# The RWKV-7 recursion of a streaming encoder step: the inverse in column halves, and the next body's first steps issued inside the state part of the body ahead

## The chip, the cores and the metric

The kernel runs as one program on the 8 cores of one Trainium2 chip. No core talks to another: each computes its own 128 rows of the output. The metric is the device time of the slowest core, in microseconds (us). A core has TensorE (PE, matrix products; PEld is its loading of stationary operands), VectorE (DVE), ScalarE (ACT), GpSimd (POOL) and SyncE (SP, which issues all DMAs here). Each engine works through its own list of instructions in the order in which the program gives them, and the lists meet only at semaphores.

## The reference, cut to what matters

A two-layer encoder step is computed for a prompt of 512 frames and for 8 running streams of 16 new frames. Layer 0 is a feed-forward half, a mixer of two groups of 8 heads (forgetting attention and RWKV-7), and a feed-forward half; layer 1 has a gated spatial mixer in place of the attention. The change touches the mixer of layer 0 alone:

```python
def step(s, inp):                       # RWKV-7, per head, 64 x 64 state
    r_t, w_t, k_t, v_t, a_t, b_t = inp
    sa = jnp.einsum('bhij,bhj->bhi', s, a_t)
    s = s * w_t[:, :, None, :] + sa[..., :, None] * b_t[:, :, None, :] + v_t[..., :, None] * k_t[:, :, None, :]
    return s, jnp.einsum('bhij,bhj->bhi', s, r_t)

def fox_block(q, k, v, cq, ck, qpos, kpos):     # forgetting attention
    s = jnp.einsum('bqhd,bkhd->bhqk', q, k) * (HEAD_DIM ** -0.5)
    bias = jnp.swapaxes(cq, 1, 2)[..., :, None] - jnp.swapaxes(ck, 1, 2)[..., None, :]
    p = jax.nn.softmax(jnp.where(kpos[None, :] <= qpos[:, None], s + bias, -jnp.inf), axis=-1)
    return jnp.einsum('bhqk,bkhd->bqhd', p, v)
```

The `c` in the bias is the running sum of the log forget values.

## The kernel before

Every float32 weight matrix is read in panels of 128 x 2048 (1 MB). SP loads a panel into a raw slot, ACT writes its rounded part `w_hi` (L405), DVE the rest `w_lo` (L419), and PE forms each product as three (`three`, L443): high by high, high by low, low by high. In the mixer two raw slots and two hi/lo slots alternate, so a panel's load waits for the split of the panel two before it, and its split waits until PE is done with that panel.

The recursion goes over four tiles of 128 rows ("bodies" X = 0 to 3, the last is the core's own), each as two chunks of 64 rows for 8 heads. For each head and chunk a 64 x 64 unit triangular matrix is inverted by doubling: a pair `q_inv` and its transposed `t_inv`, grown in levels 2 to 6. A level is: products `y1` (L1652), read out of PSUM by ACT (L1869), then products `tn` (L1661) and `qn` (L1670), which DVE adds to `t_inv` (L1998) and `q_inv` (L2003). `y1`, `tn` and `qn` are each 16 products of 64 x 64 by 64 columns. `tn` is formed at levels 2 to 5, `qn` at 2 to 6. GpSimd makes each level's mask product `lt` (L1561, L1564).

Ahead of the levels, a body masks its Gram products (`gram_b`, `gram_k`, both L1542; the masks are `gb`, L1485, and `gk`, L2073), makes the unit matrix (`q_first`, `q_unit`) and turns it (`q_turn`, L1613, read by ACT at L1925). It also turns four operands to token rows (L1629, read by ACT at L1865). After the levels comes the state part: `U`, `W`, `KV`, then for each chunk `WS` (L1723), its copy `u` (L1873, L2007), `BU` (L1733) and the state update (L2013, L2015). Inside each body the elementwise work of the next tile is done too: two low-rank products (`lora_wa`, L1528 and L1529), tanh, scan, exponentials, and in the end `abar`, `bhat` (L1471 to L1480) and `gram_b`.

Beside the recursion the other mixer work is issued at sixteen numbered points of each body by a table, `BESIDE`, one list for each of PE, ACT and DVE: the forget logits `f`, the columns `k` and `q`, the values `v`, the receptance columns `r`, `forget_sums`, the attention of four head pairs (`scores`, `turn`, `outputs`) and of two streams, and the splits of panels 7 to 16. The numbers come from a planner that orders this work by its costs and due times.

In the kernel before, body X opens with `q_turn`, `gram_k` and two turns, in this order, and `lora_wa` waits for the copies of the last turns, since they share PSUM banks 4 and 5. `gram_b` of the next body stands between `WS0` and `BU0`. The `q` columns are four tiles of 24 products of 128 columns each. The attention bias is one float32 product for each head, `ident` row by `c8` (L1262).

Of the kernel before, what the change touches and what calls it, by code (L numbers as in the profile page):

```python
# [36 lines left out]
TT = 4  # L37
# [3 lines left out]
GAIN_ROWS = 48  # L41
STREAM_ROWS = slice(96, 112)
# [22 lines left out]
def columns(table):  # L65
    at, out = 0, {}
    for name, n in table.items():
# [14 lines left out]
        q_unit+""".split(),  # L82
    "main": """gk0 gk1 tn2 qn2 kkr+ sig_g+! tn3 qn3 e+ row_mask+! scan+ tn4 qn4 floor+ ka+ kmod+ tn5 qn5 rbar+! khat+
        p_end+ qn6 kk+ abar+ kka+ bhat+ bonus+! u0 gb0+ sadd0 s0 gb1+ u1 q_first+ q_unit+ sadd1 s1
        inject_a+!""".split(),
    "last": """gk0 gk1 tn2 qn2 tn3 qn3 tn4 qn4 tn5 qn5 qn6 u0 sadd0 s0 out_a inject_b u1 sadd1 s1 yc0 yg0 yc1 yg1 yn0 y0 yn1 y1 lo0
        lo1""".split(),
}
RW_ACT = {
    "first": "tanh_w+ kk_sq+ sig_w+ sig_a+ p+ p_inv+ log+ inverse+".split(),  # L90
    "main": """tanh_w+ tanh_g+! t_first b_tok k_tok y12 v_tok a_tok sig_w+ sig_a+ G y13 kk_sq+ y14 p+ p_inv+ y15 log+
        y16 inverse+ gate+! W u0 u1""".split(),
    "last": """t_first b_tok k_tok y12 v_tok a_tok G y13 y14 y15 y16 W u0 u1 yt0 y_sq0 yt1 y_log0 y_inverse0 y_sq1
# [3 lines left out]
    "first": "lora_wa+ norm+ gram_b+".split(),  # L97
    "main": """q_turn gram_k turn_b turn_k y12 turn_v turn_a lora_wa+ tn2 qn2 G y13 tn3 qn3 y14 norm+ tn4 qn4 y15 tn5
        qn5 y16 bonus+! qn6 lora_g+! U W KV WS0 gram_b+ BU0 WS1 BU1""".split(),
    "last": """q_turn gram_k turn_b turn_k y12 turn_v turn_a tn2 qn2 G y13 tn3 qn3 y14 tn4 qn4 y15 tn5 qn5 y16 qn6  # L100
# [16 lines left out]
        k.2.3; 6: k.3.0 k.3.1 k.3.2; 7: k.3.3 q.0; 9: q.1; 10: q.2; 11: q.3; 13: v.0.0 v.0.1; 14: v.0.2  # L117
        v.0.3 v.1.0; 15: v.1.1 v.1.2 v.1.3; 16: v.2.0 v.2.1 v.2.2 v.2.3 v.3.0 v.3.1; 17: v.3.2 v.3.3; 20:
        forget_sums; 21: r.0; 22: r.1; 23: r.2; 24: r.3; 25: scores.0; 28: turn.0; 29: outputs.0; 31:
# [4 lines left out]
    "act": """2: f_functions; 3: k.0 split.7; 5: k.2; 6: split.8; 8: q.0; 10: split.9; 11: q.2; 12: split.10; 14:  # L124
        v.0; 16: v.2; 17: split.11; 19: split.12; 22: r.0; 23: r.1; 24: r.2; 25: r.3 split.13; 26:
        exponentials.0 split.14; 28: turned.0 kept.0; 32: exponentials.1; 35: turned.1; 37: kept.1
        exponentials.2; 40: turned.2; 43: kept.2; 44: exponentials.3; 47: turned.3; 49: kept.3; 50:
        cache_sums; 53: stream_exponentials.0 split.15; 54: stream_turned.0; 57: stream_exponentials.1
        stream_turned.1; 62: fox_hi; 64: split.16""",
    "dve": """0: f_rows; 1: f_logits; 3: logf; 5: k.1; 6: split.7; 7: k.3; 9: split.8; 10: q.1; 11: split.9; 12:  # L130
        q.3; 13: split.10; 16: v.1; 19: v.3 split.11; 21: forget_sums r.0 split.12; 22: r.1; 23: r.2; 25:
        r.3 masked.0; 26: normalised.0; 27: split.13; 28: turned.0; 31: masked.1; 32: normalised.1 split.14;
        34: turned.1; 37: masked.2; 38: normalised.2; 41: turned.2; 44: masked.3; 45: normalised.3; 47:
        turned.3; 53: stream_minimum.0; 54: stream_inverse.0; 56: stream_scaled.0 stream_blend.0 split.15;
        57: stream_minimum.1 stream_inverse.1; 61: stream_scaled.1 stream_blend.1 fox_lo; 65: split.16""",
}


def plan_beside():
    plan = {}  # L140
    for engine, text in BESIDE.items():
        plan[engine] = {}
        for entry in text.split(";"):
            point, names = entry.split(":")
            plan[engine][int(point)] = [(name.split(".")[0], *(int(n) for n in name.split(".")[1:]))
                                        for name in names.split()]
    return plan, 66
# [5 lines left out]
def body_steps(steps, body):  # L153

    for name in steps["first" if body < 0 else "main" if body < OWN else "last"]:
        tile = body + name.count("+")
        if "!" not in name or tile == OWN:
            yield name.rstrip("+!"), tile
# [15 lines left out]
def program(nc, io, ctx):  # L174
# [46 lines left out]
    with ExitStack() as even:  # L221
# [15 lines left out]
        lora_wa, lora_g = eb("lora_wa", [P, FOXW]), eb("lora_g", [P, FOXW])  # L237
        out_a, r_own = eb("out_a", [P, 256]), eb("r_own", [P, 4, P])
# [8 lines left out]
        c8 = eb("c8", [P, TOK])  # L247
        fox = eb("fox", [P, 4, P])
        q_blocks = eb("q_blocks", [P, NS, 4, 32])
# [73 lines left out]
    s_c, s_c8, s_store = sem("forget_sums"), sem("forget_sums_read"), sem("stored")  # L323
    s_sc, s_bs, s_ex, s_rs, s_nd, s_pt, s_pta, s_ptd, s_o, s_fox = (sem("prompt_" + n) for n in (
# [8 lines left out]
    s_mhi, s_mlo = sem("fox_hi_done"), sem("fox_lo_done")  # L333
# [145 lines left out]
    def pool_gain_rows(pool):  # L479
# [4 lines left out]
        pool.tensor_tensor(select[:, 0:16], ident[:, 0:16], ident[:, 32:48], ALU.add).then_inc(s_gsel, 1)  # L484
        pool.wait_ge(s_grow, GAIN_LOADS)
# [574 lines left out]
    def pe_beside(pe, point):  # L1060
        for what, *n in PLAN["pe"].get(point, ()):
# [20 lines left out]
            elif what == "q":  # L1082
                c = n[0] % 2
                pe_columns(pe, Q_PANEL + n[0] // 2, c, OWN_AT, Q_USES + n[0] // 2, s_mm if c else s_pm)
            elif what == "r":
# [3 lines left out]
                if n[0] == 1:  # L1089
                    pe.wait_ge(s_c8, 1)  # L1090
# [29 lines left out]
    def act_beside(act, upto, point):  # L1120
        for what, *n in PLAN["act"].get(point, ()):
            if what == "split":
                upto(E0 + n[0])
            elif what == "f_functions":
# [5 lines left out]
                act.activation(f_tmp[:, :, :], f_tmp[:, :, :], ACT.Ln, bias=1.0).then_inc(s_fa, 1)  # L1130
            elif what == "k":
# [36 lines left out]
    def dve_beside(dve, upto, point):  # L1168
        for what, *n in PLAN["dve"].get(point, ()):
            if what == "split":  # L1170
                upto(E0 + n[0])
            elif what == "f_rows":
                dve.wait_ge(s_fmm, 1)
                dve.wait_ge(s_qb0, 2)
# [6 lines left out]
            elif what == "logf":  # L1181
# [3 lines left out]
                                         op0=ALU.min, op1=ALU.subtract).then_inc(s_logf, 1)  # L1185
            elif what == "k":
                wait_columns(dve, K_PANEL + n[0] // 2, 1, 0)
                dve.tensor_copy(kT[:, n[0], :], ps[:, 7, :]).then_inc(s_ev[1], 1)
            elif what == "q":
                wait_columns(dve, Q_PANEL + n[0] // 2, 1, 0)  # L1190
                dve.tensor_scalar(q_own[:, n[0], :], ps[:, 7, 0:P], Q_SCALE, None, ALU.mult).then_inc(s_ev[1], 1)
# [38 lines left out]

    def pe_values(pe, t, quarter):
# [18 lines left out]
    def pe_scores(pe, n):  # L1250
        for h in range(2):
            rows = slice(64 * h, 64 * h + 64)
            if n == 0:
                pe.wait_ge(s_ev[h], 11)
                pe.wait_ge(s_c8, 1)
# [5 lines left out]
        for h in range(2):  # L1261
            pe.matmul(ps[:, 6 + h, :], ident[:, 2 * n + h:2 * n + h + 1].broadcast_to([P, P]), c8[:, :],  # L1262
# [43 lines left out]
    def pool_streams(pool):  # L1306
# [3 lines left out]
        pool.memset(c8[:, :], 0.0).then_inc(s_qb0, 1)  # L1310
# [93 lines left out]
    def other(h, c):  # L1404
        return c ^ h
# [9 lines left out]

    def each_head():
# [20 lines left out]
    def dve_scan(dve, X, step):  # L1437
# [1360 lines left out]
```

## Time and the profile before

| | us |
|---|---|
| median of 3 runs | 1069.82 (1068.56 to 1069.84) |
| profiled execution | 1070.16 |
| its span, first to last instruction of the slowest core (core 6) | 1068.4 |
| spans of the eight cores | 1059.0 to 1068.4 |
| PE busy, share of the span | 1015.5, 95% |
| DVE busy | 605.1, 57% |
| ACT busy | 508.9, 48% |
| DMA, share of 16 engines | 49% |

The profile is of core 6, so the kernel's time is its span and 1.8 us around it. The span falls into the first feed-forward half (to about 378 us), the mixer (to about 690 us; its recursion runs from 449 us) and the rest, which streams 111 panels. Body 0 runs from 449 to 524 us, body 1 to 585, body 2 to 633, body 3 to about 680.

### The profile page before, as it was taken

The numbers are of one execution on the slowest core, as the hardware profiler recorded it, in microseconds if no ns is written. First come the engines' busy times: TensorE is split into PE (matmuls) and PEld (weight loads), VectorE is DVE, ScalarE is ACT, GpSimd is POOL, SyncE is SP. The second block draws the span as 40 slices with busy tenths as digits, with TensorE's granted clock in tenths as the row PEclk, the third lists the DMA queues.
The fourth block names the chain that finished last, engine by engine and source line by source line (L and its number), as shares of the span: only waits on it lengthen the run. The fifth ranks groups of instructions, "written<-read, shape, count | busy, mean of one in ns | idle before, by whom it ended". The sixth has DMA issues, their size and how long they took to land.

```text
span 1068.4 us, 17513 instructions; the slowest of 8 cores (1059.0 to 1068.4 us)
## 1 busy us (share of the span) xinstructions
PE 1015.5 (95%) x7598; PEld 827.8 (77%) x7598; DVE 605.1 (57%) x651; ACT 508.9 (48%) x584; POOL 83.9 (8%) x98
## 2 busy tenths in 40 slices
PE   6999999999999989999998898899999999979997
PEld 5888888888888788778876676688878878758875
DVE  4332333323121364735356763589888888767885
ACT  5232323223121443543254533567777777566773
POOL 0000000000000120110131322010001000101000
PEclk8999999999999989999999999899999999998999
DMA  6324232222223243212224104479999999857992
GB/s 217 118 79 138 79 116 81 105 93 87 110 82 116 79 140 111 80 41 80 80 81 141 41 3 145 170 262 327 346 347 327 347 345 342 301 189 282 332 343 114
DMA packets 28091, 182.16 MB, mean 171 GB/s; under 512 B 4151, under 2 KB 4935, under 8 KB 6894
## 3 DMA queue, kind: packets, MB, share of 16 engines
q1 hardware_dynamic: 28014, 181.04, 49.3%
q8 instruction: 60, 0.98, 0.4%
q14 instruction: 17, 0.14, 0.0%
HBM read 179.17 MB, written 1.86 MB: 169 GB/s over the span
## 4 chain that ended last, share of the span: by engine, by line
PE 83%; DVE 7%; ACT 4%; DMA 3%; issue 3%; SPq 0%; POOL 0%; DVEq 0%; ACTq 0%
PE ps L443 66%; DVE w_lo L419 3%; DMA raw<-in_panels 2%; PE ps L1670 2%; ACT w_hi L405 1%; PE ps L453 1%; DMA act_memory<-in_panels 1%; PE ps L1652 1%; PE ps L706 1%; PE ps L1661 1%; PE ps L1262 1%; PE ps L2230 1%; PE ps L456 1%; PE ps L1733 1%; PE ps L1629 0%
## 5 line engine op out<-in xcount | busy, mean ns | idle before, releaser
L419 DVE TENSOR_TENSOR w_lo<-raw,w_hi 128x2048 fp32r<-128x2048 f32 x85 | 196.4, 2316 | 124.2 <-ACT w_hi L405 124.2
L405 ACT ACTIVATE w_hi<-raw 128x2048 fp32r<-128x2048 f32 x86 | 163.9, 1913 | 196.7 <-PE ps L443 194.7
L443 PE MATMUL ps<-act_hi,w_hi 128*128 128x512 f32 (+3 forms) x536 | 199.8, 373 | 5.1 <-DVE act_lo L596 5.1
L443 PE MATMUL ps<-act_lo,w_hi 128*128 128x512 f32 (+3 forms) x536 | 197.2, 368 | 0.0
L443 PE MATMUL ps<-act_hi,w_lo 128*128 128x512 f32 (+3 forms) x536 | 197.1, 368 | 0.0
L419 DVE TENSOR_TENSOR w_lo<-act_memory,w_hi 128x2048 fp32r<-128x2048 f32 x56 | 126.8, 2288 | 18.3 <-ACT w_hi L405 18.3
L443 PEld LDWEIGHTS ps<-act_hi,w_hi 128*128 128x128 f32 x536 | 103.1, 192 | 22.8 <-issue 6.1
L443 PEld LDWEIGHTS ps<-act_lo,w_hi 128*128 128x128 f32 x536 | 103.2, 192 | 16.8 <-issue 0.7
L443 PEld LDWEIGHTS ps<-act_hi,w_lo 128*128 128x128 f32 x536 | 103.1, 192 | 16.2
L443 PE MATMUL ps<-w_hi,m_hi 128*128 128x512 f32 x272 | 110.3, 405 | 1.6 <-DVE w_lo L419 1.6
L443 PE MATMUL ps<-w_hi,m_lo 128*128 128x512 f32 x272 | 107.7, 396 | 0.0
L443 PE MATMUL ps<-w_lo,m_hi 128*128 128x512 f32 x272 | 107.4, 395 | 0.0
L405 ACT ACTIVATE w_hi<-act_memory 128x2048 fp32r<-128x2048 f32 x56 | 105.6, 1912 | 2.9 <-DMA act_memory<-in_panels 2.4
L856 DVE TENSOR_TENSOR silu_hid<-silu_hid,ps 128x512 f32<-128x512 f32 x22 | 15.1, 688 | 130.3 <-PE ps L443 130.3
L443 PE MATMUL ps<-w_hi,hid_hi 128*128 128x512 f32 x176 | 68.8, 391 | 1.6 <-DVE w_lo L419 1.6
L443 PE MATMUL ps<-w_hi,hid_lo 128*128 128x512 f32 x176 | 68.5, 389 | 0.0
L443 PE MATMUL ps<-w_lo,hid_hi 128*128 128x512 f32 x176 | 68.5, 389 | 0.0
L443 PEld LDWEIGHTS ps<-w_hi,m_hi 128*128 128x128 f32 x272 | 51.4, 189 | 13.6 <-DVE w_lo L419 2.2
L443 PEld LDWEIGHTS ps<-w_hi,m_lo 128*128 128x128 f32 x272 | 51.4, 189 | 11.8
L443 PEld LDWEIGHTS ps<-w_lo,m_hi 128*128 128x128 f32 x272 | 51.6, 190 | 10.3
L443 PE MATMUL ps<-w_hi,ht_hi 128*128 128x512 f32 x132 | 53.5, 405 | 1.0 <-DVE w_lo L419 1.0
L443 PE MATMUL ps<-w_hi,ht_lo 128*128 128x512 f32 x132 | 52.0, 394 | 0.0
(342 smaller groups left out, 1480.9 us busy)
## 6 DMA issues: line engine op xcount, KB each, us to landing
raw<-in_panels SPq DMA_DIRECT2D x87, 1024.0 KB, 5.8
act_memory<-in_panels SPq DMA_DIRECT2D x56, 1024.0 KB, 9.9
x<-in_panels SPq DMA_DIRECT2D x18, 1024.0 KB, 9.7
x<-in_x SPq DMA_DIRECT2D x4, 512.0 KB, 7.6
k_cache<-in_k_cache SPq DMA_DIRECT2D x2, 1024.0 KB, 6.3
v_cache<-in_v_cache SPq DMA_DIRECT2D x2, 1024.0 KB, 7.8
consts<-in_consts SPq DMA_DIRECT2D x1, 928.0 KB, 6.1
g_post<-in_norm_g SPq DMA_DIRECT2D x1, 512.0 KB, 13.3
```

The source lines that it names most:

```text
L405: act.activation(hi[slot][:, :], raw_slots[raw_slot(i)], ACT.Copy).then_inc(s_hi, 1)
L419: dve.tensor_tensor(lo[slot][:, :], raw_slots[raw_slot(i)], hi[slot][:, :].bitcast(F32), ALU.subtract).then_inc(s_lo, 1)
L443: mm = pe.matmul(out, left[a], right[b], start=(first and n == 0), stop=(last and n == 2))
L453: pe.matmul(out, left(b)[0], right(b)[n], start=(first and b == n == 0), stop=False)
L456: mm = pe.matmul(out, left(b)[1], right(b)[0], start=False, stop=(last and b == 3))
L706: mm = pe.matmul(ps[:, 6 + half, k * P:(k + 1) * P], yp[:, at:at + P], scales[:, :], start=False, stop=True, skip_group_check=True)
L856: dve.tensor_tensor(hid[:, j % 2, :], silu[:, j % 2, :], ps[:, j % 2 * 4 + 2, :], ALU.mult).then_inc(s_hid, 1)
L1262: pe.matmul(ps[:, 6 + h, :], ident[:, 2 * n + h:2 * n + h + 1].broadcast_to([P, P]), c8[:, :], start=False, stop=True).then_inc(s_sc, 1)
L1652: mm = pe.matmul(ps[part(c), h, part(j)], lt[rows, part(hh)], t_inv[rows, part(hh)], start=True, stop=True)
L1661: mm = pe.matmul(ps[part(other(h, c)), 1 + h, part(4 + j)], q_inv[part(c), part(hh)], y1[part(c), part(hh)], start=True, stop=True)
L1670: mm = pe.matmul(ps[part(c), 3, part(hh)], y1[part(c), part(hh)], q_inv[part(c), part(hh)], start=True, stop=True)
L1733: mm = pe.matmul(ps[part(h), 4 + c, part(j)], b_tok[part(c), head(j, h)], u_tok[part(c), part(hh)], start=False, stop=(j == 3), skip_group ...
```

## The change

The inverse's products are no longer formed over all columns. At level `lv` only one half of the columns of `t_inv` and `q_inv` changes, in alternate groups of 2^(lv-1); the products `tn` and `qn` now have 32 moving columns instead of 64, taken in such groups, and DVE's two adds cover 128 x 256 elements instead of 128 x 512:

```diff
+    def level_half(a, lv, side):
+        return a.rearrange("p (n s w) -> p n s w", s=2, w=2 ** (lv - 1))[:, :, side, :]
     def pe_qn(pe, X, step, lv):
-                mm = pe.matmul(ps[part(c), 3, part(hh)], y1[part(c), part(hh)], q_inv[part(c), part(hh)],
-                               start=True, stop=True)
+                mm = pe.matmul(ps[part(c), 3, 32 * hh:32 * hh + 32], y1[part(c), part(hh)],
+                               level_half(q_inv[part(c), part(hh)], lv, Q_SIDE), start=True, stop=True)
     def dve_qn(dve, X, step, lv):
-        step(dve.tensor_tensor(q_inv, q_inv, ps[:, 3, :], ALU.add), f"qn{lv}", X)
+        Q = level_half(q_inv, lv, Q_SIDE)
+        step(dve.tensor_tensor(Q, Q, ps[:, 3, 0:2 * P].rearrange("p (n w) -> p n w", w=2 ** (lv - 1)), ALU.add),
+             f"qn{lv}", X)
```

The next body's Gram masks, unit turn, first level and `gram_k` move into the body ahead of it. The order of PE's steps in bodies 0 to 2 becomes the second list; `+` marks a step of the next tile, `!` one that is there for the last tile only, `?` one that is there for all but the last:

```diff
-    "main": """q_turn gram_k turn_b turn_k y12 turn_v turn_a lora_wa+ tn2 qn2 G y13 tn3 qn3 y14 norm+ tn4 qn4 y15 tn5
-        qn5 y16 bonus+! qn6 lora_g+! U W KV WS0 gram_b+ BU0 WS1 BU1""".split(),
+    "main": """tn2 qn2 lora_w+ lora_a+ y13 tn3 qn3 y14 norm+ tn4 qn4 turn_b turn_k y15 tn5 qn5 turn_v turn_a y16
+        G bonus+! qn6 lora_g+! gram_b+? U W gram_b+! KV WS0 q_turn+ BU0 y12+ WS1 gram_k+ BU1""".split(),
```

DVE and ACT follow: `abar` and `bhat` of the next tile stand ahead of `qn6`, the masks `gb` and the unit matrix ahead of `u0`, `gk` after `u1`; ACT reads the next unit turn and the next `y12` between `u0` and `u1`. `gram_b` of tiles 1 to 3 now writes banks 4 and 5, and `KV`, which takes these banks after it, waits for its masks:

```diff
     def pe_KV(pe, X, step):
         pe.wait_ge(s_rwa, A["G", X])
         if X < OWN:
-            pe.wait_ge(s_rwd, V["floor", X + 1])
+            pe.wait_ge(s_rwd, V["gb1", X + 1])
```

`lora_wa` is split in two, each half waiting for a state update two bodies back. Three more things are in the diff. The queries of the own tile are formed with the tokens as the stationary operand, in one product chain of 512 columns, and then turned:

```diff
-                c = n[0] % 2
-                pe_columns(pe, Q_PANEL + n[0] // 2, c, OWN_AT, Q_USES + n[0] // 2, s_mm if c else s_pm)
+                pe_queries(pe, *n)
+            elif what == "q_turn":
...
+                for t in range(4):
+                    mm = pe.transpose(ps[:, 7, t * P:(t + 1) * P], q_tok[:, t * P:(t + 1) * P], ident[:, :])
...
+    def pe_queries(pe, quarter):
...
+        for k in (2 * quarter, 2 * quarter + 1):
+            mm = three(pe, ps[:, 6, :], [a[:, k, OWN_AT:TOK] for a in acts], [a[:, k % 4, :] for a in blocks(i)],
+                       k == 0, k == KD - 1)
```

The forget sums are kept as a rounded part and the rest, in rows 0 to 7 and 32 to 39 of one tile (ACT writes the first, DVE the second), so that the bias product takes operands of the same kind as the panels' products:

```diff
-            pe.matmul(ps[:, 6 + h, :], ident[:, 2 * n + h:2 * n + h + 1].broadcast_to([P, P]), c8[:, :],
+            row = 2 * n + h
+            pe.matmul(ps[:, 6 + h, :], select[:, row:row + 1].broadcast_to([P, P]), sums[:, :],
                       start=False, stop=True).then_inc(s_sc, 1)
```

The table `BESIDE` is written anew (the last of the three in the diff counts; the first part of PE's list is shown). `f` now stands ahead of body 0's levels:

```diff
-    "pe": """0: f; 1: f_turn; 2: k.0.0 k.0.1 k.0.2; 3: k.0.3 k.1.0 k.1.1; 4: k.1.2 k.1.3 k.2.0; 5: k.2.1 k.2.2
-        k.2.3; 6: k.3.0 k.3.1 k.3.2; 7: k.3.3 q.0; 9: q.1; 10: q.2; 11: q.3; 13: v.0.0 v.0.1; 14: v.0.2
-        v.0.3 v.1.0; 15: v.1.1 v.1.2 v.1.3; 16: v.2.0 v.2.1 v.2.2 v.2.3 v.3.0 v.3.1; 17: v.3.2 v.3.3; 20:
+    "pe": """1: f; 2: f_turn; 3: k.0.0 k.0.1 k.0.2; 5: k.0.3 k.1.0 k.1.1 k.1.2 k.1.3 k.2.0; 8: k.2.1 k.2.2 k.2.3
+        k.3.0 k.3.1 k.3.2 k.3.3; 9: q.0; 10: q.1 q.2 q.3; 13: q_turn v.0.0 v.0.1 v.0.2; 14: v.0.3 v.1.0
+        v.1.1 v.1.2 v.1.3 v.2.0 v.2.1 v.2.2 v.2.3 v.3.0 v.3.1; 17: v.3.2 v.3.3; 19: forget_sums; 21: r.0
```

DVE's and ACT's lists put the splits of panels 8 and 9 at point 10, ahead of the masks `gb` of body 1.

## Rows read from the trace of the kernel before

**Rows 1.** Windows of core 6: span, busy us of each engine, PEclk, DMA share, GB/s.

```profile
449.00:524.00 75.00, 73.65 (x1041) 59.36 (x1039) 35.43 (x50) 30.23 (x47) 13.70 (x19) 1.00 0.20 72
524.00:585.00 61.00, 55.49 (x963) 44.02 (x962) 32.66 (x64) 27.29 (x46) 10.39 (x12) 1.00 0.30 97
585.00:633.00 48.00, 40.70 (x924) 32.20 (x922) 34.87 (x62) 21.46 (x47) 14.42 (x22) 0.93 0.07 24
633.00:690.00 57.00, 50.04 (x968) 38.86 (x961) 24.69 (x44) 22.06 (x36) 12.46 (x16) 0.91 0.38 136
690.00:1068.00 378.00, 362.17 (x1658) 290.77 (x1656) 309.61 (x245) 266.23 (x245) 14.90 (x10) 0.98 0.87 299
```

**Rows 2.** What PE waited for, 449 to 640 us: total us, times, longest.

```profile
PE ps L1528 <- ACT g_pre L1865: 3.7, 3, 2.0
PE ps L1661 <- ACT x L1869: 2.7, 3, 1.0
PE ps L1733 <- DVE x L2007: 1.9, 2, 1.3
PE ps L1723 <- DVE state L2015: 1.1, 1, 1.1
```

**Rows 3.** Chain that ended last, pieces in order of time: start, us, what.

```profile
464.16 4.30 PE ps L443 x18
...
501.85 2.83 PE ps L443 x24
...
568.62 1.91 PE ps L1262 x4
...
586.57 0.60 PE ps L1629 x4
587.19 1.09 ACT g_post L1865 x2
...
593.20 1.06 PE ps L1661 x32
```

**Rows 4.** Timeline, PE: starts of small products.

```profile
459.77 0.27 PE L1528 MATMUL ps<-tanh_w,lora_wa 64*128 64x128 f32 x1
...
459.88 0.27 PE L1528 MATMUL ps<-tanh_w,lora_wa 64*128 64x128 f32 x1
...
460.68 0.32 PEld L1073 LDWEIGHTS ps<-ident,c 8*128 8x128 f32 x4
...
541.10 0.70 PE L1661 MATMUL ps<-x 64*64 64x64 f32 x32
541.62 1.10 PE L1670 MATMUL ps<-x 64*64 64x64 f32 x32
542.55 1.04 PE L1679 MATMUL ps<-g_pre,gK 64*64 64x64 f32 x30
```

**Rows 5.** The four turns of the logits by source line: ns of one, min/median/max.

```profile
L1073 PEld LDWEIGHTS ps<-ident,c x4: 133/136/137, 460.7 to 460.9; 8*128 8x128 f32 x4
```

**Rows 6.** Groups by line, 449 to 690 us: records, busy us, mean ns, idle before.

```profile
L1670 PE MATMUL ps<-x 64*64 64x64 f32 x640 | 22.9, 221 | 0.0
...
L2003 DVE TENSOR_TENSOR x<-x,ps 128x512 f32<-128x512 f32 x20 | 13.7, 686 | 5.0 <-PE ps L1670 5.0
...
L1869 ACT ACTIVATE x<-ps 128x512 f32<-128x512 f32 x20 | 11.9, 595 | 37.2 <-PE ps L1652 37.1
L1661 PE MATMUL ps<-x 64*64 64x64 f32 x512 | 11.6, 230 | 3.5 <-ACT x L1869 3.5
```

**Rows 7.** Timeline, ACT and DVE in bodies 0 and 1: readers and splits.

```profile
511.45 0.42 DVE L2013 TENSOR_TENSOR state<-state,ps 128x256 f32<-128x256 f32 x1 [0.34 <-PE ps L1733]
...
512.59 2.28 DVE L419 TENSOR_TENSOR w_lo<-raw,w_hi 128x2048 fp32r<-128x2048 f32 x1
...
525.38 0.76 DVE L2073 TENSOR_TENSOR gK<-ps,consts 128x256 f32<-128x256 f32 x2 [4.06 <-PE ps L1542]
...
541.71 1.91 ACT L405 ACTIVATE w_hi<-raw 128x2048 fp32r<-128x2048 f32 x1
```

More of the change, by code:

```diff
@@ L96 @@
 RW_PE = {
-    "first": "lora_wa+ norm+ gram_b+".split(),
-    "main": """q_turn gram_k turn_b turn_k y12 turn_v turn_a lora_wa+ tn2 qn2 G y13 tn3 qn3 y14 norm+ tn4 qn4 y15 tn5
-        qn5 y16 bonus+! qn6 lora_g+! U W KV WS0 gram_b+ BU0 WS1 BU1""".split(),
-    "last": """q_turn gram_k turn_b turn_k y12 turn_v turn_a tn2 qn2 G y13 tn3 qn3 y14 tn4 qn4 y15 tn5 qn5 y16 qn6
+    "first": "lora_w+ lora_a+ norm+ gram_b+ q_turn+ y12+ gram_k+".split(),
+    "main": """tn2 qn2 lora_w+ lora_a+ y13 tn3 qn3 y14 norm+ tn4 qn4 turn_b turn_k y15 tn5 qn5 turn_v turn_a y16
+        G bonus+! qn6 lora_g+! gram_b+? U W gram_b+! KV WS0 q_turn+ BU0 y12+ WS1 gram_k+ BU1""".split(),
+    "last": """tn2 qn2 y13 tn3 qn3 y14 tn4 qn4 turn_b turn_k y15 tn5 qn5 turn_v turn_a y16 G qn6
         U W KV WS0 YB0 BU0 WS1 YB1 YA0 BU1 mean0 YA1 var0 mean1 var1""".split(),
@@ L130 @@
[L130 to L133, printed above, removed]
+        exponentials.2; 40: turned.2; 43: kept.2; 44: exponentials.3; 47: turned.3 kept.3; 50: cache_sums;
@@ L156, in body_steps @@
         tile = body + name.count("+")
-        if "!" not in name or tile == OWN:
-            yield name.rstrip("+!"), tile
+        if ("!" not in name or tile == OWN) and ("?" not in name or tile != OWN):
+            yield name.rstrip("+!?"), tile
 def step_counts(steps):
@@ L246, in program @@
         q_own = eb("q_own", [P, 4, P])
-        c8 = eb("c8", [P, TOK])
+        with ExitStack() as rows:
+            c8 = sb("c8", [P, TOK], F32, rows)
+        sums = eb("sums", [P, TOK], F32R)
         fox = eb("fox", [P, 4, P])
+        q_tok = fox[:, :, :].rearrange("p j t -> p (j t)")
         q_blocks = eb("q_blocks", [P, NS, 4, 32])
@@ L1497, in act_sigmoid @@
     def act_sigmoid(act, X, step, i):
-        act.wait_ge(s_rwe, E["lora_wa", X])
+        act.wait_ge(s_rwe, E[("lora_w", "lora_a")[i], X])
         for j in range(4):
@@ L1651, in pe_y1 @@
                 rows = part(other(h, c))
-                mm = pe.matmul(ps[part(c), h, part(j)], lt[rows, part(hh)], t_inv[rows, part(hh)], start=True, stop=True)
+                mm = pe.matmul(ps[part(c), bank + h, part(j)], lt[rows, part(hh)], t_inv[rows, part(hh)],
+                               start=True, stop=True)
         step(mm, f"y1{lv}", X)
@@ L1835, in pe_mixer @@
                 pe_YA(pe, X, step, 0)
+            if more:
+                pe_gram_k(pe, X + 1, step)
             pe_beside(pe, point + 14)
```

407 lines of the change are left out of this document (266 added, 141 removed).

## The prediction

> **What bounds the kernel now.** I read the windows first, by body [rows 1]. In body 0 PE is busy for 73.65 of 75.0 us and in body 1 for 55.49 of 61.0, so there a microsecond of PE work that goes is nearly a microsecond of time. In body 2 it is 40.70 of 48.0, and DVE is busy for 34.87 of them: there the hand-overs between the engines count as much as the work. After the mixer PE is busy for 362 of 378 us with the DMA queues at 0.87; the loads of that stretch wait for slots that the mixer sets free, so I let the stretch move as a whole with the mixer's end.
>
> Next I read what PE waited for between 449 and 640 us [rows 2]. No wait is long. The largest, 3.7 us in three, is the opening of a body: `lora_wa` cannot start until ACT has copied the turned operands. The next is the wait of `tn` for ACT's copy of `y1`, 0.9 us each time, and all its waits come to 3.5 [rows 6]. Two more, 1.9 and 1.1 us, lie in the state part, where PE has nothing to put between `WS`, `u`, `BU` and the new state.
>
> Then the chain of waits in order of time [rows 3]: it runs through PE for nearly all of bodies 0 and 1, and at the opening of body 2, from 585 us on, it leaves PE after the turns at 587.19 for ACT's copies and exponentials, until `tn2` starts at 593.20.
>
> **The change part by part.** The sum is made against the profiled execution, 1070.2 us, which lies 0.3 above the median of the runs.
>
> *Queries.* Before, four tiles of 24 products with 128 columns take 2.83 us each [rows 3], 11.3 in all. After, there are 24 products of 512 columns. Eighteen of that kind took 4.30 us, 0.239 each [rows 3], so 5.7, and four turns of 128 columns, which took 0.60 at a body's opening [rows 3]. Saved: 11.3 - 6.3 = 5.0. It lies in body 0, where PE is the bound, and I take it whole. The copies go from four small ones to one on ACT and one on DVE, and both engines have more than half of body 0 free.
>
> *Attention bias.* Two products for a head pair take 1.91 us [rows 3], and the chain passes through such a pair four times. As products of the panels' kind they take 2 x 0.239 = 0.48. Saved: 4 x 1.43 = 5.7. The forget sums have 40 rows instead of 8 with the same moving columns, which I cost at nothing on PE. The additional DVE step (about 0.7) is hidden behind `r.0`, 24 products like those of a query tile (2.8) that don't wait for it; without that cover it would cost those 0.7.
>
> *Half-wide products.* The records count two for each product, 32 for a set: 640 for `qn` and 512 for `tn` [rows 6], so 20 and 16 sets. From start to start a `tn` set takes 0.52 us and a `qn` set 0.93 [rows 4]. The number of products and of loaded operands stays; only the moving columns halve. Lower bound of the gain: zero. Four products with 8 columns follow each other with about 62 ns between their loads (0.32 less the 0.136 of one load, by 3) [rows 4, 5], as slowly as a 64-column one in its quarter of the array (`tn`: 0.52 / 8 = 65 ns). Upper bound: half of each set, 16 x 0.26 + 20 x 0.465 = 13.5. In `qn`, which uses two quarters, a record takes 0.93 / 16 = 58 ns, and with 128 columns (`lora_wa`) 110 ns [rows 4]; these two lie on a line that gives 32 ns at 32 columns. The 8-column case loads 128-column operands and here they have 64, so the line is nearer. I take three fifths of the upper bound, 8.0.
>
> Here a rule speaks against the change. The Trainium skill, page "TensorEngine Tiling (Array Packing)", section "Instruction Overhead", says that each matmul has an overhead of about 60 cycles, so that a matmul with one moving column takes as long as one with 60. By it 32 columns would cost what 64 do, and this term would be zero; the trace agrees for 8 columns against `tn` and does not for `qn` against 128 columns.
>
> *Half-wide adds.* DVE's 36 adds take 0.69 us each [rows 6]; one over 256 elements takes 0.42 [rows 7]. That is 9.7 us of DVE work (the upper bound), but DVE waits for PE far more than the reverse. Only some adds end a wait of PE, most of all `qn6`. I take 1.5; the lower bound is zero, if the alternate groups of two elements at level 2 are read more slowly.
>
> *Opening of a body.* With the unit turn, `y12` and `gram_k` done in the body ahead, `tn2` can start as soon as `BU1` has been issued. The 3.7 us of waiting at `lora_wa` go [rows 2]. The three moved steps (about 0.6 each) fill the state part's waits, 1.9 + 1.1 [rows 2]: 3.0 more. Together 6.7; at best also the rest of the opening's ACT pieces, 2 more; at worst 2, if the turns meet the same copies later.
>
> *What is added.* In body 0 `f` now stands ahead of the levels and the `k` columns cannot come before its logits, so the first levels have nothing beside them. What is late then: `tn2` after the two masks of `gram_k`, 0.8 [rows 7]; `tn3` and `tn4` after ACT's copies, 0.7 each with the hand-over [rows 6]; `norm` behind the sigmoid, a table load and a square on ACT, about 1 by my estimate. In the state part, between `WS0` and `BU0`, 0.8. `KV` waits for `gb1` of the next tile, which stands behind the splits of panels 8 and 9 on DVE (1.91 on ACT and 2.28 on DVE each) [rows 7]; PE has the queries' products meanwhile, so I count 1.0. Body 1's first levels cost another 1.0. Sum: 6.0, between 2 and 12. Behind `KV` on PE stand `WS0`, the unit turn and all values' products, so what it waits for, they wait for.
>
> *Discount.* About half of the bias and the products, 6.9 us, falls into bodies 2 and 3, where PE was idle for 15% and 12% of the time [rows 1]. I take half of that as turned into waits: 3.5.
>
> Sum: 1070.2 - 5.0 - 5.7 - 8.0 - 1.5 - 6.7 + 6.0 + 3.5 = 1052.8. Predicted: 1053 us, 1.6% less.
>
> **The rivals.**
>
> *The half-wide products cost what the wide ones do.* For it: the 62 ns at 8 columns. Against it: `qn` and `lora_wa` on one line. Time: 1052.8 + 8.0 = 1061. This is the outcome by the page's rule above.
>
> *All of the halves counts and the fillers cover.* The products bring 13.5, nothing is discounted: 1052.8 - 5.5 - 3.5 = 1044. For it: the chain is PE's through all of bodies 0 and 1. Against it: body 2.
>
> *Slower.* The next tile's elementwise chain now stands ahead of this body's own last steps on DVE: four steps of 0.69 ahead of `qn6`, and the masks (0.76) and two more steps of 0.69 ahead of `u0`. If the recursion, and not PE's work, sets the time, each of three bodies pays 2.8 + 2.1 = 4.9, and body 0 pays both splits too, 2 x (1.91 + 2.28) = 8.4: 23 us, of which 1.0 is in the sum. It decides once it passes the gain of 17.4. Time: 1052.8 + 22 = 1075. For it: DVE's 73% in body 2. Against it: `u0` must wait for `W`, its copy and `WS0` in any case (three steps of about 0.6 and their hand-overs, some 2.5 us by my estimate), and DVE can do these steps meanwhile.
>
> *No change.* Everything but the queries turns into waits, because the serial hand-overs of the levels set the length of all four bodies: 5.0 and 6.0 cancel, about 1070. Against it: the busy shares of bodies 0 and 1.
>
> **How the numbers follow.** The likeliest case, 1053 with its own range of 1046 to 1059, has 0.50. The products that cost the same have 0.20, the full gain 0.13, slower 0.10, no change 0.07. The range from 1041 to 1065 holds the first three but for their tails. Two runs of this kernel differ by about 0.2% at most, which is what a measurement can tell: faster by more than that has 0.83, within it 0.07, slower 0.10.
>
> **What would show it.** In the profile after: `tn` and `qn` sets start 0.35 and 0.6 us apart or less (the line), or 0.52 and 0.93 as before (the floor). Queries: 24 products of 512 columns in 5.7 us and a turn. Bias: 0.48 for a pair. No wait of `lora_w` for ACT's copies, and `tn2` right behind `BU1`. New waits: `tn3` and `norm` on ACT in body 0, `KV` on DVE's `gb`. I am wrong if the waits of PE in bodies 0 and 1 grow by more than 15 us in total, if `KV` waits for more than 3 us in each body, if the granted clock in bodies 1 to 3 falls well below the 0.91 to 1.00 of before because PE idles more, or if the mixer ends early and the stretch after it is longer by the same amount.

## The result, and the profile after

The changed kernel takes 1079.59 us (median; 1069.23 to 1131.10), the kernel before beside it 1070.49 (1068.56 to 1074.94). The ratio is 1.0064, 95% interval 1.0043 to 1.0084: slower by 0.6%, where 1.6% less was predicted. Here and below, the ratios leave out executions in which one die was longer than the other by more than 1% at a lower clock, or which were over 1.5% above the fastest.

The spans of the eight cores say more than the time. Before, they lay between 1059.0 and 1068.4 us. After, by core:

```profile
core 0: 1080.9 us, clock 0.970
core 1: 1061.3 us, clock 0.990
core 2: 1057.5 us, clock 0.991
core 3: 1075.5 us, clock 0.977
core 4: 1069.3 us, clock 0.978
core 5: 1057.1 us, clock 0.993
core 6: 1057.3 us, clock 0.989
core 7: 1076.0 us, clock 0.975
```

Four cores got shorter and four longer, and the long ones are those with the lower clock. The kernel's time is that of the slowest core. The windows of [rows 1] for one core of each kind; first core 0, with columns as there:

```profile
449.00:524.00 75.00, 66.29 (x963) 51.74 (x962) 33.98 (x47) 27.98 (x43) 13.85 (x18) 0.95 0.20 72
524.00:585.00 61.00, 57.94 (x642) 48.74 (x640) 20.16 (x42) 18.85 (x34) 7.11 (x6) 0.78 0.12 40
585.00:633.00 48.00, 39.43 (x900) 31.80 (x902) 34.52 (x67) 25.83 (x51) 19.18 (x21) 0.93 0.28 96
```

Then core 5:

```profile
449.00:524.00 75.00, 68.45 (x1012) 53.08 (x1013) 34.96 (x51) 29.28 (x45) 17.40 (x20) 1.00 0.23 72
524.00:585.00 61.00, 54.28 (x964) 44.40 (x962) 31.45 (x63) 28.11 (x48) 16.14 (x19) 1.00 0.30 97
585.00:633.00 48.00, 40.04 (x956) 32.56 (x955) 33.96 (x67) 21.64 (x49) 17.45 (x18) 0.96 0.07 25
```

In body 1 core 0 has a granted clock of 0.78. It is busier there than core 5 (57.94 us against 54.28) and gets through 642 PE records where core 5 does 964. A busy share that rises while the count falls is work at half speed. Finer windows show where that begins. Core 0:

```profile
546.00:548.00 2.00, 1.34 (x20) 0.44 (x12) 1.93 (x4) 2.00 (x2) 1.11 (x2) 1.00 0.03 8
548.00:550.00 2.00, 0.80 (x2) 0.34 (x3) 2.00 (x3) 1.04 (x2) 1.94 (x2) 0.87 0.00 0
550.00:552.00 2.00, 2.00 (x4) 0.48 (x3) 1.25 (x1) 0.00 (x0) 1.83 (x1) 0.50 0.03 8
554.00:556.00 2.00, 0.88 (x27) 0.77 (x24) 1.52 (x4) 0.00 (x0) 0.00 (x0) 1.00 0.67 279
558.00:560.00 2.00, 2.00 (x28) 1.88 (x20) 1.80 (x2) 0.00 (x0) 0.00 (x0) 0.50 0.03 8
560.00:562.00 2.00, 2.00 (x11) 2.00 (x11) 0.00 (x0) 0.00 (x0) 0.00 (x0) 0.50 0.90 283
```

Core 5, which is 3.2 us ahead at the forget sums:

```profile
544.00:546.00 2.00, 0.13 (x1) 0.03 (x1) 1.97 (x4) 1.84 (x2) 1.86 (x3) 1.00 0.01 4
550.00:552.00 2.00, 1.04 (x11) 0.87 (x11) 2.00 (x4) 0.00 (x0) 0.00 (x0) 1.00 0.99 369
560.00:562.00 2.00, 2.00 (x20) 2.00 (x20) 1.96 (x5) 0.15 (x1) 0.00 (x0) 1.00 0.03 8
```

In both cores PE is idle twice between 544 and 556 us, for 1.9 us ahead of the forget sums and for 1.1 us ahead of the turns of `b` and `k`. In core 5 the clock stays at 1.00. In core 0 it falls to 0.50 (1.2 GHz of 2.4), comes back, falls again between 556 and 558 and then stays there for 23.9 us, through the `r` columns, with PE busy: 11 records in 2 us against 20. Cores 3, 4 and 7 do the same; each has one stretch of 23.9 us that begins between 553 and 558. The two waits are of the same length on all eight cores (1.86 to 1.87 and 1.12 us), so their length does not tell which cores lose the clock.

What PE waited for in bodies 0 and 1 of core 5, which answers to [rows 2] (us in total, times, longest):

```profile
PE ps L1738 <- DVE t L1538: 2.2, 2, 1.1
PE ps L1159 <- DVE vtok L1262: 1.9, 1, 1.9
PE ps L1818 <- issue: 1.3, 1, 1.3
PE ps L1761 <- ACT x L2010: 1.2, 2, 0.8
PE ps L1775 <- DVE gK L2159: 0.9, 1, 0.9
PE ps L1775 <- ACT x L2006: 0.8, 1, 0.8
```

The wait for `lora_wa` is gone. New are the forget sums (L1159) behind DVE's copy of the last value tile, 1.9, the turns of `b` and `k` (L1738) behind `floor`, 1.1 in each body, and the first levels.

The products, groups by line as in [rows 6] (records, busy us, mean ns; `tn` is now L1775, `qn` L1784, their adds L2145 and L2152):

```profile
L1784 PE MATMUL ps<-x 64*64 64x32 f32 x640 | 22.7, 220 | 0.0
...
L1775 PE MATMUL ps<-x 64*64 64x32 f32 x512 | 11.0, 221 | 5.3 <-ACT x L2006 4.4 <-DVE gK L2159 0.9
...
L2152 DVE TENSOR_TENSOR x<-x,ps 128x256 f32<-128x256 f32 x20 | 8.4, 419 | 4.5 <-PE ps L1784 4.2
L2145 DVE TENSOR_TENSOR x<-x,ps 128x256 f32<-128x256 f32 x16 | 6.7, 417 | 25.6 <-PE ps L1775 25.5
```

And the starts in the timeline of core 5, beside [rows 4] and [rows 3]:

```profile
540.99 0.67 PE L1775 MATMUL ps<-x 64*64 64x32 f32 x32
541.48 1.04 PE L1784 MATMUL ps<-x 64*64 64x32 f32 x30
...
585.01 0.73 PE L1343 MATMUL ps<-sums,select 128*128 128x512 f32 x2
```

From `tn` to `qn` it is 0.49 us, where 64 columns took 0.52, and `qn` takes 22.7 us in all, where it took 22.9: the narrower products take PE as long as the wide ones did. The bias of a head pair takes 0.73 us of busy time; before, its two products (four records) took 1.91.

### The profile page after: what moved, and what is told of

It reads as the page before. It is cut to its first block, busy times and chain, and to the rows that moved or that the text cites. A ratio compares the mean times of both kernels' runs of the same rounds, so it can differ in the third digit from the quotient of the medians.

```text
span 1080.9 us, 17375 instructions; the slowest of 8 cores (1057.1 to 1080.9 us)
## 1 busy us (share of the span) xinstructions
PE 1018.5 (94%) x7522; PEld 830.3 (77%) x7522; DVE 598.2 (55%) x652; ACT 509.2 (47%) x584; POOL 92.9 (9%) x99
## 3 DMA queue, kind: packets, MB, share of 16 engines
HBM read 179.17 MB, written 1.86 MB: 167 GB/s over the span
## 4 chain that ended last, share of the span: by engine, by line
PE 83%; DVE 7%; ACT 4%; issue 4%; DMA 1%; POOL 0%; SPq 0%; DVEq 0%; ACTq 0%
PE ps L496 68%; DVE w_lo L472 2%; ACT w_hi L458 1%; PE ps L506 1%; PE ps L1784 1%; PE ps L761 1%; DMA raw<-in_panels 1%; PE ps L1761 1%; PE ps L1738 1%; PE ps L1775 1%; PE ps L2388 1%; PE ps L509 1%; PE ps L563 1%; PE ps L747 1%; PE ps L1382 0%
## 5 line engine op out<-in xcount | busy, mean ns | idle before, releaser
L496 PE MATMUL ps<-act_hi,w_hi 128*128 128x512 f32 (+2 forms) x504 | 192.1, 381 | 4.8 <-DVE act_lo L651 4.4
L496 PE MATMUL ps<-act_lo,w_hi 128*128 128x512 f32 (+2 forms) x504 | 190.7, 378 | 0.0
L496 PE MATMUL ps<-act_hi,w_lo 128*128 128x512 f32 (+2 forms) x504 | 190.5, 378 | 0.0
L496 PEld LDWEIGHTS ps<-act_hi,w_hi 128*128 128x128 f32 x504 | 99.1, 197 | 22.8 <-issue 5.0
L496 PEld LDWEIGHTS ps<-act_lo,w_hi 128*128 128x128 f32 x504 | 99.3, 197 | 16.3 <-issue 0.2
L496 PEld LDWEIGHTS ps<-act_hi,w_lo 128*128 128x128 f32 x504 | 99.1, 197 | 16.4
## 6 DMA issues: line engine op xcount, KB each, us to landing
g_post<-in_norm_g SPq DMA_DIRECT2D x1, 512.0 KB, 12.7
```

Of the source, the lines that this page charges most:

```text
L496: mm = pe.matmul(out, left[a], right[b], start=(first and n == 0), stop=(last and n == 2))
```

## The experiments

Two numbers sum up each kernel below: the time from the first `KV` product of body 0 to that of body 1, read from the timeline of each core, and how many of the 8 cores had a stretch of over 12 us at half clock between 540 and 600 us, counted in windows of 1 us. The time is the median of all runs; the ratio is to the runs of the kernel before on the same chip, whose medians were 1070.2 to 1071.7 us.

| kernel | `KV` to `KV`, us | cores with the stretch | time, us | ratio to before (95%) |
|---|---|---|---|---|
| before | 67.8 to 67.9 | 0 | 1070.49 | |
| changed | 67.1 to 67.2 (4 cores), 79.9 to 85.3 (4) | 4 | 1079.59 | 1.0064 (1.0043 to 1.0084) |
| changed, second trace | 67.1 to 67.2 (7), 79.9 (1) | 1 | 1072.92, one run | |
| side plan of before | 84.8 to 87.1 | 8 | 1103.19 | 1.0306 (1.0281 to 1.0331) |
| fill in body 1 | 69.6 to 69.7 | 0 | 1078.17 | 1.0043 (1.0022 to 1.0065) |
| full width | 67.9 to 68.0 | 0 | 1077.99 | 1.0019 (0.9981 to 1.0057) |
| before with halves alone | 67.4 to 67.8 | 0 | 1072.25 | 1.0017 (0.9999 to 1.0036) |
| splits later | 74.6 to 81.2 | 8 | 1081.53 | 1.0100 (1.0072 to 1.0129) |
| values spread | 66.4 to 66.5 | 0 | 1071.29 | 1.0001 (0.9968 to 1.0033) |
| before with two gaps | 85.0 to 89.7 | 8 | 1093.68 | 1.0229 (1.0177 to 1.0281) |
| gaps, filled in part | 82.6 to 88.2 | 8 | 1089.16 | 1.0170 (1.0155 to 1.0184) |
| gaps, filled whole | 76.4 to 76.5 | 0 | 1074.31 | 1.0043 (1.0017 to 1.0069) |
| values spread and fill | 65.9 to 66.4 | 0 | 1067.56 | 0.9967 (0.9954 to 0.9980) |
| the same, `f` in parts | 65.9 to 67.8 | 0 | 1067.19 | 0.9960 (0.9944 to 0.9975) |
| values spread, full width | 67.0 to 67.1 | 0 | 1069.05 | 0.9982 (0.9963 to 1.0001) |

My theory after the first trace: the new order leaves PE with little to do at about 545 us, and where the clock then falls, the dense `r` columns run at half of it. Rival 1: the new waits alone cost the time. Rival 2: the half-wide products do.

**The gaps, on the kernel before.** This is the test of cause: does idle time alone, with nothing else changed, bring the loss? Two waits were put into body 1 of the kernel before, ahead of the forget sums and of `r.1`:

```diff
+                if X == 1 and lv < 5:
+                    pe.wait_ge(s_rwd, V["scan" if lv == 3 else "kmod", X + 1])
                 pe_beside(pe, point + 2 * lv - 2)
```

> The kernel before with two waits added in body 1 and nothing else: PE waits for DVE's scan of the next tile ahead of the forget sums, and for its kmod ahead of r.1, some 2 us each, so that it idles where its side work stood ready. Theory (the clock): some cores get a long half-clock stretch behind these gaps; those cores lose 10 to 18 us, 1078 to 1088. Rival 1 (a wait costs its own length): 2 to 5 us more than before on every core, no half-clock stretch of over 10 us in body 1, 1072 to 1076.

Measured: 1093.68, above both. What PE waited for in core 0, and its windows:

```profile
PE ps L443 <- DVE t L1455: 4.8, 1, 4.8
PE ps L1099 <- DVE junk L1444: 3.6, 1, 3.6
```

```profile
546.00:550.00 4.00, 3.11 (x5) 0.65 (x6) 0.84 (x1) 0.00 (x0) 0.00 (x0) 0.57 0.51 217
562.00:566.00 4.00, 4.00 (x21) 4.00 (x20) 0.00 (x0) 0.00 (x0) 0.00 (x0) 0.50 0.09 37
```

The gaps were longer than I had thought, 3.6 and 4.8 us. They come to 8.4, but `KV` to `KV` grew by 17 to 22 us. All 8 cores have a half-clock stretch of 13.6 to 27.3 us behind the second gap. Then the gaps were filled with products of the unit matrix that nobody reads, the waits left in place:

```diff
+                    pe_fill(pe, 0, 10)            # second run: 16 if lv == 3 else 22
                     pe.wait_ge(s_rwd, V["scan" if lv == 3 else "kmod", X + 1])
```

> The kernel before with the same two waits in body 1 as in the gap experiment, and ahead of each of them ten 128-column products of the unit matrix (some 0.2 us each by the fill experiment, so about the length of a gap). The waits stay, only PE has columns to move meanwhile. Theory (the clock): no half-clock stretch of over 10 us in body 1 and the 17 to 22 us that the gaps cost there shrink to the waits themselves, 2 to 6 us: 1072 to 1077 us. Rival 1 (the waits themselves, by what they hold up, cost those 17 to 22 us): as with the gaps, 1088 to 1098.

> The kernel before with the same two waits in body 1, and now 16 and 22 unit-matrix products ahead of them: ten took 2.50 us and left 1.16 and 2.40 us of waiting, 3.59 and 4.83 stood there without any. Sixteen take 3.9 and 22 take 5.4, so nothing is left to wait for. The path from body 0's KV to body 1's KV is as long by its waits as in the gap experiment. Theory (the clock): with no idle stretch left the r columns run at the full clock, this part takes 73 to 78 us instead of the 85 to 90 of both gap runs (67.8 in the kernel before), and the time is 1076 to 1082 us. Rival 1 (the waits themselves cost all of it): 85 to 90 again, 1088 to 1094 us.

Ten products did not decide it. They took 2.50 us and left this in core 0:

```profile
PE ps L443 <- DVE t L1459: 2.4, 1, 2.4
PE ps L1103 <- DVE junk L1448: 1.2, 1, 1.2
```

The stretch stayed on all cores and the expectation of 1072 to 1077 was missed. With 16 and 22 products neither wait is left, and core 0 reads, ahead of the forget sums and in the `r` columns:

```profile
546.00:550.00 4.00, 4.00 (x35) 2.27 (x37) 1.45 (x3) 0.00 (x0) 0.00 (x0) 1.00 0.70 262
558.00:562.00 4.00, 4.00 (x39) 4.00 (x37) 2.46 (x4) 0.00 (x0) 0.00 (x0) 1.00 0.63 217
```

The clock is 1.00, the `r` columns run at 39 records in 4 us where they ran at 21, and `KV` to `KV` takes 76.4 to 76.5 us on every core: the 8.7 more than before are about the length of the two waits. The other 8.5 to 13 us of the gap kernel were clock. This settles rival 1 for these two waits: with the same waits for the same steps, what PE does meanwhile decides. In the changed kernel the cores without the stretch speak against it, since their mixer is shorter than before (below). `KV` to `KV` lies in the 73 to 78 us that the theory gave; the time, 1074.31, lies below its 1076 to 1082.

**The order of the side work.** First I gave the changed kernel the whole table of the kernel before's order:

> The changed kernel with one edit: the work beside the recursion stands where the kernel before had it (six value quarters at the start of body 1's levels, two more behind them, the forget sums one point later), instead of eleven value quarters in the state part of body 0. Theory (the clock): cores that lose time in the changed kernel lose it because PE has little to do at about 545 us and the granted clock then stays at half for 23.9 us; with 6 value quarters (about 1.4 us each) back in that place PE has work there, the long half-clock stretch is gone on all cores, the spans of the eight cores lie within 1% and the time is 1056 to 1064 us. Rival 1 (new serial waits alone set the time): body 1 keeps its length, 1076 to 1084. Rival 2 (the half-wide products make PE look idle): the half-clock stretch stays, 1075 to 1085.

It failed, 1103.19, and for the theory's reason. That table moves `f` and the splits too. PE waited for these in core 0, first from 452 to 458 us:

```profile
PE ps L1106 <- DVE c L1217: 5.4, 1, 5.4
```

Then it waited at the turns (L1716, from 553 to 557 us) and for a split (L474, from 572 to 576):

```profile
PE ps L474 <- DVE w_lo L450: 3.9, 1, 3.9
PE ps L1716 <- DVE t L1516: 3.6, 1, 3.6
```

Around the first all eight cores have 17 to 21 us at half clock, behind the last 23.9. Next only three steps were moved, to take away the 1.9 us of the forget sums:

```diff
-    act: 17: split.11 split.12; 19: forget_sums r.0;     dve: 18: v.3 split.11;
+    act: 17: split.11; 19: forget_sums; 20: split.12 r.0;     dve: 17: v.3; 18: split.11;
```

> The changed kernel with ACT's split of panel 12 moved behind its y14 and token copies, ACT's copy of r.0 behind that, and DVE's copy of the last value tile one point earlier, so that forget_sums no longer waits 1.9 us for that copy. Theory (the clock falls after PE has been thin at about 545 us): the wait goes, the 23.9-us half-clock stretch becomes rarer, undisturbed cores 1 to 2 us shorter, 1068 to 1075 us. Rival 1 (waits alone): 1 to 2 us less than the changed kernel, 1077 to 1079, and the stretch stays on about half of the cores.

It was a miss: 1081.53. The wait moved instead of going. In core 0 PE now waits ahead of the `r` columns:

```profile
PE ps L496 <- DVE sums L1268: 2.6, 1, 2.6
```

With the gap there all 8 cores have a stretch at half clock, of 13.6 to 34.1 us. The third attempt moved work into the thin place:

```diff
-    pe: 14: v.0.3 ... v.2.0 v.2.1 v.2.2 v.2.3 v.3.0 v.3.1; 17: v.3.2 v.3.3; 19: forget_sums;
+    pe: 14: v.0.3 ... v.2.0 v.2.1; 16: v.2.2 v.2.3; 17: v.3.0 v.3.1; 18: v.3.2 v.3.3; 20: forget_sums;
-    act: 14: v.0 v.2; 17: split.11 split.12; 19: forget_sums r.0;
+    act: 14: v.0; 16: v.2; 18: split.11; 20: split.12 forget_sums r.0;
```

> The changed kernel with six of the value quarters moved from the state part of body 0 (where eleven stood in a row) into the first levels of body 1, two at each of three places, and with panels 11 and 12 split and the forget sums made behind them. PE's work is the same. Theory (the clock): PE is dense at 545 us, no core has the 23.9-us half-clock stretch in body 1, the slowest core is near the undisturbed ones, 1062 to 1069 us. Rival 1 (waits alone): body 1 is 2 to 5 us shorter on undisturbed cores, but about half of the cores keep the stretch, 1072 to 1078.

Body 1 did as the theory expected: no core has the stretch, and `KV` to `KV` is 66.4 to 66.5 us on all. The time, 1071.29, was missed: shorter drops of 3 to 10 us are left in bodies 0, 2 and 3 (at 457, 577 to 605, 642 to 680), and the slowest core of the trace (1067.5 us) has four of them.

**Fill.** Unit-matrix products in the changed kernel's body 1 alone, then at the other waits of the spread version:

```diff
+    def pe_fill(pe, bank, n):
+        for _ in range(n):
+            pe.matmul(ps[:, bank, 384:512], ident[:, :], ident[:, :], start=True, stop=True)
```

> The changed kernel with 27 extra 128-column products of the unit matrix in body 1, written to a part of PSUM that nobody reads: 8 ahead of the forget sums, 10 ahead of the turns of b and k, 3 ahead of three of the tn sets. They add work and take no wait away. Theory (the clock): the half-clock stretch of 23.9 us in body 1 becomes rare or goes, 1058 to 1068 us although PE does about 6 us more. Rival 1 (waits alone): as the changed kernel or slower, 1079 to 1086. Rival 2 (half-wide products): the stretch stays, 1079 to 1086.

> The spread version with unit-matrix products put where PE still waited in its trace: 4 ahead of tn2 and 3 ahead of tn3 of body 0, 2 ahead of the norm there, 5 ahead of the turns of b and k in bodies 0 to 2, 5 ahead of tn3 of body 2, 3 and 5 ahead of tn3 and tn5 of body 3. Theory (the clock): the stretches of 7 to 14 half-clock us at 457, 577 to 605 and 642 to 665 us become rarer, the slowest core loses about 25 instead of 42 half-clock us, 1062 to 1068 us, faster than before. Rival 1 (waits alone): as the spread version or 1 to 2 us slower, 1070 to 1073.

The first fill (24 products by the trace, not 27: the `tn` sets are two) took the stretch away on all 8 cores but missed its time. In the profiled execution cores 2 to 5 ran from about 965 us to the end at a granted clock of 0.81, some 12 us more than the others there, for a reason that was not found; of the other four the slowest, 1071.1 us, would have missed it too, with drops of 7 to 10 us in bodies 2 and 3. The level of 0.81 stands late in three more traces: the side plan's (cores 0, 1, 4 and 5), that of the later splits (6 and 7) and that of the gaps (2 and 3). It lengthens the profiled executions of these; `KV` to `KV` lies ahead of it. The second hit: 1067.56, 0.3% faster than before and so about 1% faster than the change as it stood. The slowest core of its trace has 1065.8 us at a clock of 0.990.

> The spread version with unit-matrix products, but in body 0 the 24 products of f go in three parts (9 ahead of y12, 9 behind it, 6 behind y13) in place of the 3 unit-matrix products there, so that they stand where PE waited 0.81 us each for ACT's copies of the unit turn and of y13. Theory: body 0 is 1 to 2 us shorter, 1064 to 1067 us, and the full clock is kept there. Rival 1: the waits move to the logits behind f and the time is that of the unit-matrix version, 1067 to 1068.

That came out as rival 1 has it: 1067.19, just above the theory's range and in the rival's. PE then waits 1.6 us for the masks of `gram_k`, where it had waited 0.9 in the spread version, six of the eight cores show a drop of 3.4 us there, and body 0 is not shorter (66.5 to 68.0 us to `KV`, against 66.4 with the fill). This is the fastest version run, level with the one before it.

**The halves.** Undone in the changed kernel, put alone into the kernel before, and undone in the spread version:

```diff
-    ps[..., 2 * P + 32 * j:2 * P + 32 * j + 32], ..., level_half(y1[...], lv, T_SIDE)
+    ps[..., part(4 + j)], ..., y1[part(c), part(hh)]
```

> The changed kernel with the column halves undone: tn and qn take all 64 columns again and the adds all columns; the order, the queries and the bias stay as changed. Theory (the clock, set by the order of the work): the half-clock stretch stays on some cores, 1078 to 1092. Rival 2 (the half-wide products cause it): the stretch goes, 1058 to 1068. Products: if 32 columns cost on PE what 64 do (floor), an undisturbed core is 1 to 4 us longer than in the changed kernel, from the adds alone; if they follow the line of the prediction, 8 to 12 us longer.

> The kernel before with the column halves alone: tn and qn with 32 moving columns, the adds over half of the columns; order, queries and bias as before. If the prediction's term holds: -8.0 - 1.5, 1060 to 1062. If 32 columns cost what 64 do: 1066 to 1070, from the adds alone. Rival 2 (the half-wide products make the granted clock fall): 1074 to 1085, with a half-clock stretch in body 1. Theory (the clock, by order): no such stretch.

> The spread version with the column halves undone (64 columns in tn and qn, whole adds). If the halves are worth what equal cores showed (3 to 4 us at the same granted clock) and cost little clock once PE is dense: 1071 to 1075 us. If the narrower products cost as much clock as they save (halves alone on the kernel before: 1072.25 against 1071.65): 1068 to 1071, as the spread version.

Halves alone do not make the kernel before faster: 1072.25 (1.0017), above the 1066 to 1070 that go with equal products. At full width the changed kernel hit neither range: 1077.99, though no core of its trace has the stretch. The stages, as medians over the cores:

| us | first `gram_b` to `KV` 0 | to `KV` 1 | to `KV` 2 | to `KV` 3 | to the first `mean` |
|---|---|---|---|---|---|
| before | 62.9 | 67.8 | 46.3 | 45.5 | 9.9 |
| changed, the 4 cores without the stretch | 66.2 | 67.2 | 44.0 | 41.6 | 8.6 |
| changed, full width | 66.9 | 67.9 | 47.9 | 42.0 | 8.6 |
| before, halves alone | 62.6 | 67.4 | 48.9 | 45.6 | 9.1 |

From the third row to the second it is 5.7 us. About 2 of them, in bodies 0, 1 and 3, come with no change of the clock and fit the shorter adds. The 3.9 in body 2 also hold drops of 3 to 10 us that full width had at 577 to 605 us. The second trace of the changed kernel has such drops too, and its body 2 takes 46.6 us against the 47.9 of full width:

> The changed kernel unaltered, for a second trace of its eight cores. Theory (the clock): again some cores, not all, have a half-clock stretch of more than 20 us that begins between 550 and 560 us, and they are 10 to 20 us longer than the rest; 1072 to 1083 us. If none has it, the stretch in the first trace was an accident.

It has the long stretch on one core instead of four. One trace is thus too little to judge rival 2, but every execution lists the mean granted clock of each core. Over the executions that the ratios count:

| order of the work | whole columns: median clock of a core, cores at or below 0.980 | halves: the same |
|---|---|---|
| before | 0.988, 6 of 160 | 0.9845, 14 of 96 |
| changed | 0.988, 10 of 56 | 0.983, 45 of 120 |
| spread | 0.992, 0 of 72 | 0.987, 10 of 64 |

In each order the clock is lower with the halves, by 0.0035, 0.005 and 0.005 (95% intervals, by resampling whole executions: 0.002 to 0.005, 0.003 to 0.007, 0.0025 to 0.008). Of a span of 1065 us that is an estimated 4 to 5 us of full clock, nearly what the halves saved by stage. So the spread version at full width came out as its second case has it, 1069.05, where the halves had 1071.29. In the two traces of the changed kernel the cores with the long stretch have 0.970 to 0.979. At full width the ten cores at or below 0.980 are all pairs of neighbours, as in the traces with the level of 0.81; in the changed kernel 25 of the 45 have a neighbour above 0.980. So rival 2 is right in part: the changed kernel loses clock through the halves as well as through the order of its work, and the long stretch itself is probably rarer without them. How the halves do it is not shown. The full-width kernel waits just as long for the forget sums (1.95 us) and none of its 8 traced cores has the stretch.

## Why the prediction was wrong, step by step

- *Queries, -5.0, and bias, -5.7*: about right. A full-rate product of 512 columns takes 0.23 us and the four turns 0.66 busy. A pair's bias takes 0.73 busy where 0.48 was counted and 1.91 had stood, so it saved about 4.7.
- *Half-wide products, -8.0*: wrong, they saved no time on PE. A `tn` set went from 0.52 to 0.49 us, all `qn` sets from 22.9 to 22.7. The rival with the chance of 0.20 had this right, and so had the rule that it quotes: the Trainium skill, "TensorEngine Tiling (Array Packing)", "Instruction Overhead". I had drawn a line through two sizes, 64 and 128 columns, of which the smaller lay on the floor already. The rule does not contradict those two rows, as the prediction has it: both sizes lie above its 60. And the halves go with a lower clock (above), a cost that the sum does not have.
- *Half-wide adds, -1.5*: the adds fell from 686 to 419 ns as predicted, and are worth some 2 us.
- *Opening of a body, -6.7*: the wait went, and no `lora_w` waits for ACT's copies. What the three moved steps filled was not measured by itself.
- *Added waits, +6.0, and discount, +3.5*: too small. From the first `gram_b` to the first `mean` PE's busy time fell by 9.2 us (209.8 in core 0 before, 200.6 in core 5 after) and its idle time rose by 6.0 (21.0 to 27.0). If the 6.7 of waiting went as counted, that is 12.7 us of new waits, against 9.5 in the sum. The idle time grew in the first two bodies (1.2 to 5.3 and 3.1 to 5.8 us); `KV` of body 0 comes 3.3 us later, though queries worth 2.8 us less stand ahead of it.
- So the mixer of a core without the stretch is about 4.8 us shorter (227.6 against 232.4, the sums of the rows above), not 17.4.
- *The clock* is the failed step that turned the sign. The prediction named it among what would prove it wrong ("the granted clock in bodies 1 to 3 falls well below the 0.91 to 1.00 of before because PE idles more") but gave it no price and no chance. What the runs showed in its place: it fell to 0.78 in body 1 on four cores. From `KV` to `KV` that cost 12.7 us on two of them, and 18 on the two that also paused for 3 us at 510 (below), against a gain of about 5. With eight cores and a time set by the slowest, one such core is enough. That lost clock costs this is shown by the gaps, filled and unfilled; the new order and the halves both take part in it here, and the runs do not part their shares.
- *The slower rival*, DVE's elementwise work ahead of `qn6` and `u0`, had the right side and the wrong mechanism. In bodies 0 and 1 `U` (L1803) doesn't appear among the waits, and `BU` waits 0.7 us in all.

The clock is also where the way of adding up failed. I had priced each new wait at its own length, some 0.7 to 1.9 us. The Trainium skill, "TensorE: Matmul & The Clock Gate", "HAM oscillation — how this bites in real kernels", says that idle gaps between bursts of products bring the clock down, so that the next burst starts slow. The trace agrees: waits of 3.6 and 4.8 us cost 17 to 22. In the changed kernel waits of 1.9 and 1.1 us stood ahead of the loss on four cores of eight.

What stays open: why the same order and the same waits lose the clock on some cores and not on others, why the halves lower it, and whether other products than the `r` columns would have brought it back sooner. No run tested any of these.

## What to carry to other kernels

When PE sets the time, price a new wait by the work that comes behind it, not by its length: look at the granted clock around the wait, and ask which dense stretch would run at half. Work taken out of a thin place to shorten a serial part elsewhere may cost more than it saves; leave dense products there, or put idle ones. Narrower products that take as long as the wide ones may cost clock; compare the granted clocks of many executions, not of one trace. On several cores read the spans of all of them, since a drop that strikes one core in eight sets the time.

## What the runs showed of the hardware

- The clock stays low while PE is busy. In core 0 PE was busy for all of 558 to 566 us at 0.50, and the stretch lasted 23.9 us; in the other kernels such stretches lasted 13.6 to 34.1. Nearly all of it is `r` products of 130 columns, with weight loads busy for 2.00 of 2.00 us. The same products run at 1.00 where the gap is filled, and in core 5 behind the same waits. The Trainium skill, "TensorE: Matmul & The Clock Gate", "The HAM clock gate (the "warmup" mystery)", says that sustained activity releases the clock; here PE was busy for nearly all of that time before the clock rose, and the measurement decides.
- A fill that left part of a gap did not keep the clock: with 1.2 and 2.4 us left of 3.6 and 4.8, all eight cores still fell.
- PE paused inside a set of products with no wait that the trace shows: in `KV` of body 1 of core 5 1.3 us after 15 of 32 records, and in core 0 3.3 us inside `y1` of the next tile (the trace gives "issue"; core 3 has 3.0 there). The clock of core 0 was at half for 6.8 us right behind the latter. I did not find the cause.
- 32 moving columns of a 64 x 64 float32 product take what 64 do: 220 ns for a record against 221, and 0.49 us for a `tn` set against 0.52. In three orders of the work the granted clock of a core was lower by 0.0035 to 0.005 with them.
- A granted clock of 0.81 stood, from a start between 964 and 991 us to the end, on neighbouring pairs of cores (two or four of the eight) in four traces; such a core was some 12 us longer there.
